# One pair of rows ahead in the conditioning, the squares' means inside the next product, u stored by group, 1088 columns

## The edit

In the opening, the sums of the third pair of rows are asked of TensorE before the first product, and those of the fourth after its second row. `gemm` takes a function `within`, called in the middle of the second and of the third chunk: the means of a key's or query's squares are computed there, during the next tile's product, and the line and its squares lie in a pair of buffers by parity. The scratch tensor of u is laid out by group, so that a store writes four runs of 128 values a partition and a load reads one run; the gated product is copied into rows of its own and stored in one run, with three rotating rows and a semaphore each, and the attention no longer waits for all of these stores. The third chunk of every product has 360 columns in place of 364. Some waits and semaphores are renamed or merged.

```diff
@@ -196,6 +196,7 @@
         ptb = put("ptb", [P, 3, 512], offset=o_ap + 4 * G * SEQ)
+        y_last = put("y_last", [P, 2, NT], offset=o_ap + 4 * G * SEQ + 12 * 512)
         o_kt = at[0]
...
@@ -269,7 +270,7 @@
         gate_d = nc.dram_tensor("gate_d", [3 * KT, P, NT], F32).ap()
-        u_d = nc.dram_tensor("u_d", [TT + 1, P, D], F32).ap()
+        u_d = nc.dram_tensor("u_d", [KT, P, (TT + 1) * P], F32).ap()
         q_d = nc.dram_tensor("q_d", [H, P, NT], F32).ap()
...
@@ -353,6 +355,9 @@
 
+        def width(c):
+            return min(CW, TOK - CW * c)
+
         def pieces(s):
...
@@ -410,10 +415,20 @@
         def y_place(g):
-            return st[:, g % 2, :]
+            return st[:, (4, 0, 1)[g % 3], :]
+
+        def y_out(g):
+
+            return y_place(g)[:, 0:TOK] if g < KT - 2 else y_last[:, g - (KT - 2), 0:TOK]
+
+        def y_sem(g):
+            return yb_st[g % 3 if g < KT - 2 else 0]
 
...
             return st[:, 2 + g % 2, :]
+
+        def pair_of(parity):
+            return stage(2 * parity), stage(2 * parity + 1)
 
...
@@ -947,7 +962,8 @@
                         act.wait_ge(tm_ev, e + 1)
-                        act.dma_start(u_d[t, 0:c, 512 * half:512 * (half + 1)], u_place(k)[0:c]).then_inc(u_st[k % 4], 16)
+                        act.dma_start(u_d[TU * half:TU * (half + 1), 0:c, P * t:P * (t + 1)].rearrange("g p c -> p g c"),
+                                      flat(u_place(k)[0:c], P)).then_inc(u_st[k % 4], 16)
                     else:
...
@@ -1036,20 +1052,32 @@
 
-            def qk_tile(n, s, idx):
+            def qk_out(n, s, idx, parity):
+                line, squares = pair_of(parity)
                 act.wait_ge(prod, n + 1)
                 round_next(n, s)
-                wait(act, qk_ok, idx)
-                nc.scalar.activation(chunks(stage(0)), product(s), ACT.Copy)
-                nc.scalar.activation(chunks(stage(1)), product(s), ACT.Square).then_inc(ev_act, 1)
-                for c in range(CH):
+                wait(act, qk_ok, idx - 1)
+                nc.scalar.activation(chunks(line), product(s), ACT.Copy)
+                nc.scalar.activation(chunks(squares), product(s), ACT.Square).then_inc(ev_act, 1)
+
+            def qk_logs(idx, parity, which):
+                _, squares = pair_of(parity)
+                for c in ((0, 1), (2,))[which]:
                     act.wait_ge(qk_mm, CH * idx + (c + 1))
-                    nc.scalar.activation(st[:, 2, CW * c:CW * (c + 1)], aux[:, c % 2, 0:CW], ACT.Ln,
+                    nc.scalar.activation(squares[:, CW * c:CW * (c + 1)], aux[:, c % 2, 0:CW], ACT.Ln,
                                          bias=eps[:, 0:1]).then_inc(qk_rt, 1)
+
+            def qk_root(idx, parity):
+                _, squares = pair_of(parity)
                 act.wait_ge(qk_rt, CH * idx + CH)
-                nc.scalar.activation(stage(3), stage(2), ACT.Exp, scale=-0.5).then_inc(qk_ri, 1)
-
-            act.wait_ge(tl_st, 48)
+                nc.scalar.activation(squares, squares, ACT.Exp, scale=-0.5).then_inc(qk_ri, 1)
+
+            def qk_norm(idx, parity):
+                qk_logs(idx, parity, 0)
+                qk_logs(idx, parity, 1)
+                qk_root(idx, parity)
+
+            act.wait_ge(out_dma, 16 * 5)
             for j in range(NKV):
...
@@ -1066,27 +1094,40 @@
 
+            def values_out():
+                act.dma_start(new_v_p[0, 0].rearrange("(t p) n d -> p t (n d)", p=P), vtok[:, 0:TT, :]).then_inc(out_dma, 16)
+                act.dma_start(new_v_s[0, 0].rearrange("j n d -> j (n d)"), vtok[0:DEC, TT + 1, :]).then_inc(out_dma, 16)
+
             act.wait_ge(vg_ok, TT + 1)
-            for j in range(NKV):
-                qk_tile(N_KV + NKV + j, (N_KV + NKV + j) % 2, j)
+            qk_out(N_KV + NKV, (N_KV + NKV) % 2, 0, 0)
             act.wait_ge(kv_ev, CH * NKV)
-            act.dma_start(new_v_p[0, 0].rearrange("(t p) n d -> p t (n d)", p=P), vtok[:, 0:TT, :]).then_inc(out_dma, 16)
-            act.dma_start(new_v_s[0, 0].rearrange("j n d -> j (n d)"), vtok[0:DEC, TT + 1, :]).then_inc(out_dma, 16)
+            values_out()
+            qk_norm(0, 0)
+            qk_out(N_KV + NKV + 1, (N_KV + NKV + 1) % 2, 1, 1)
+            qk_norm(1, 1)
+            qk_out(N_Q, N_Q % 2, NKV, 0)
             keys_out(0)
-            qk_tile(N_Q, N_Q % 2, NKV)
+            qk_norm(NKV, 0)
+            qk_out(N_Q + 1, (N_Q + 1) % 2, NKV + 1, 1)
             keys_out(1)
             query_out(0, 0)
-            qk_tile(N_Q + 1, (N_Q + 1) % 2, NKV + 1)
-            query_out(0, 1)
             with act.Fori(1, H // 2) as i:
                 for j in range(2):
-                    qk_tile(2 * i + (N_Q + j), (N_Q + j) % 2, 2 * i + (NKV + j))
-                    query_out(i, j)
+                    qk_norm(2 * i + (NKV + j - 1), 1 - j)
+                    qk_out(2 * i + (N_Q + j), (N_Q + j) % 2, 2 * i + (NKV + j), j)
+                    query_out(i, j - 1)
 
             def load_u(g):
-                act.dma_start(flat(u_back(g)[:, 0:SEQ], P), u_d[0:TT, :, P * g:P * (g + 1)].rearrange("t p c -> p t c"))\
-                    .then_inc(u_ld[g % 2], 16)
-                act.dma_start(u_back(g)[0:DEC, SEQ:SEQ + P], u_d[TT, 0:DEC, P * g:P * (g + 1)]).then_inc(u_ld[g % 2], 16)
+                act.dma_start(u_back(g)[:, 0:SEQ], u_d[g, :, 0:SEQ]).then_inc(u_ld[g % 2], 16)
+                act.dma_start(u_back(g)[0:DEC, SEQ:SEQ + P], u_d[g, 0:DEC, SEQ:SEQ + P]).then_inc(u_ld[g % 2], 16)
+
+            def last_logs():
+                qk_logs(NKV + H - 1, 1, 0)
+
+            def last_query():
+                qk_logs(NKV + H - 1, 1, 1)
+                qk_root(NKV + H - 1, 1)
+                query_out(H // 2 - 1, 1)
 
...
@@ -1102,29 +1143,27 @@
 
-            token_group(G_UB, {1: (u_prefetch,), 2: (first_queries,)})
+            token_group(G_UB, {0: (last_logs,), 1: (last_query, u_prefetch), 2: (first_queries,)})
             act.wait_ge(dist_ok, 3)
...
                 act.wait_ge(yt_tr, g + 1)
-                cols = vt[:, 0:TT, P * g:P * (g + 1)]
-                nc.scalar.activation(cols, flat(aux[:, :, :].rearrange("p h n -> p (h n)"), P), ACT.Copy)
-                nc.scalar.activation(vt[:, TT, P * g:P * g + DEC], acc[:, mix_slot(g), 2, 2 * P:2 * P + DEC], ACT.Copy)\
+                nc.scalar.activation(y_out(g)[:, 0:SEQ], aux[:, :, :].rearrange("p h n -> p (h n)"), ACT.Copy)
+                nc.scalar.activation(y_out(g)[:, SEQ:TOK], acc[:, mix_slot(g), 2, 2 * P:2 * P + DEC], ACT.Copy)\
                     .then_inc(yt_ev, 1)
...
                 act.wait_ge(yt_ev, g + 1)
-                act.dma_start(flat(yb_d[g, :, 0:SEQ], P), cols).then_inc(yb_st, 16)
-                act.dma_start(yb_d[g, :, SEQ:TOK], vt[:, TT, P * g:P * g + DEC]).then_inc(yb_st, 16)
+                act.dma_start(yb_d[g, :, 0:TOK], y_out(g)).then_inc(y_sem(g), 16)
 
...
             load_q(1)
-            act.wait_ge(out_dma, 16 * 4)
+            act.wait_ge(out_dma, 16 * 7)
 
...
@@ -1137,8 +1176,6 @@
                     i = FIRST[a] + b
-                    if i == 0:
-                        act.wait_ge(yb_st, 32 * KT)
                     if i % 2 == 0:
...
@@ -1208,6 +1245,8 @@
 
+            for k in range(3):
+                act.wait_ge(yb_st[k], (64, 32, 32)[k])
             act.wait_ge(o_lo, len(ATT))
...
@@ -1296,6 +1334,7 @@
 
+            own.mark(nc.vector.memset(acc[:, :, CH - 1, TOK - CW * (CH - 1):CW], 0.0))
             own.mark(nc.vector.memset(s_acc[:, :], 0))
...
@@ -1595,53 +1634,60 @@
 
-            def square_parts(idx):
+            def square_parts(idx, parity):
+                _, squares = pair_of(parity)
                 dve.wait_ge(ev_act, idx + (N_KV + NKV + 1))
-                nc.vector.tensor_copy(sq_hi[:, :], stage(1)).then_inc(qk_sq, 1)
+                nc.vector.tensor_copy(sq_hi[:, :], squares).then_inc(qk_sq, 1)
                 dve.wait_ge(qk_sq, 2 * idx + 1)
-                nc.vector.tensor_tensor(sq_lo[:, :], stage(1), sq_hi[:, :].bitcast(F32), ALU.subtract).then_inc(qk_sq, 1)
-
-            def scaled_qk(idx, out_pieces, gain):
+                nc.vector.tensor_tensor(sq_lo[:, :], squares, sq_hi[:, :].bitcast(F32), ALU.subtract).then_inc(qk_sq, 1)
+
+            def scaled_qk(idx, parity, out_pieces, gain):
+                line, root = pair_of(parity)
                 dve.wait_ge(qk_ri, idx + 1)
                 for out, a, b in out_pieces:
-                    ins = nc.vector.scalar_tensor_tensor(out, st[:, 0, a:b], gain, st[:, 3, a:b], ALU.mult, ALU.mult)
+                    ins = nc.vector.scalar_tensor_tensor(out, line[:, a:b], gain, root[:, a:b], ALU.mult, ALU.mult)
                 ins.then_inc(qk_ok, 1)
...
             def scaled_key(j):
-                scaled_qk(j, [(kT[:, j, 0:SEQ], 0, SEQ), (kT[:, j, SEQ + PAST:NKEY], SEQ, TOK)], par[:, R_GK:R_GK + 1])
+                scaled_qk(j, j, [(kT[:, j, 0:SEQ], 0, SEQ), (kT[:, j, SEQ + PAST:NKEY], SEQ, TOK)], par[:, R_GK:R_GK + 1])
 
...
 
```

(105 more changed lines are left out.)

## What the kernel has to compute

```python
def trunk_layer(x, c, q_pos, cache, W):
    mod = jax.nn.silu(c) @ W['w_ada'] + W['b_ada']
    sh1, sc1, g1, sh2, sc2, g2 = jnp.split(mod[:, None, :], 6, axis=-1)
    h = rms_norm(x, W['g_norm1']) * (1 + sc1) + sh1
    a_in, b_in, q, k, v, qi, ki, wi, gl = split_cols(h @ W['w_in'])
    ...
    z = jax.nn.gelu(b_in)
    u = z[..., :D_GMLP]
    vg = layer_norm(z[..., D_GMLP:], W['ln_v_g'], W['ln_v_b'])
    y_b = (u * spatial_gate(vg, W['w_s'], W['b_s'], L)) @ W['w_pb']   # 8 groups of 128 channels
    q = rms_norm(q.reshape(B, T, N_HEADS, HEAD_DIM), W['g_q'])
    k = rms_norm(k.reshape(B, T, N_KV, HEAD_DIM), W['g_k'])
    o = sparse_attention(q, k_all, v_all, qi, ki_all, wi, q_pos, topk, min(Q_BLOCK, T))
    m = gates[:, :, 0] * y_a + gates[:, :, 1] * y_b + gates[:, :, 2] * (o @ W['w_pc'])
    x = x + g1 * (m @ W['w_o'])
    h2 = rms_norm(x, W['g_norm2']) * (1 + sc2) + sh2
    return x + g2 * (jnp.square(jax.nn.relu(h2 @ W['w_1'] + W['b_1'])) @ W['w_2'] + W['b_2'])
```

## Baseline

| | |
|---|---|
| median of 3 runs | 2567.43 us (2566.47 to 2575.48) |
| the profiled execution | 2572.29 us, span 2570.4 us |
| busy, share of the span | TensorE 2412.6 us (94%), its weight loads 2211.1 us, VectorE 1240.7 us (48%), GpSimd 1171.2 us (46%), ScalarE 719.1 us (28%) |
| mean granted clock of TensorE | 0.976 of full speed |
| chain that ended last | TensorE 74%, issue 12%, VectorE 5%, GpSimd 4%, ScalarE 3%, DMA 2% |
| matmuls of 364 columns in full products (L1890) | 3408 + 1704 + 2160 + 1080 + 1536 + 768 = 10,656 |
| DMA | 252,503 packets, 228.97 MB, 89 GB/s over the span; 223,234 packets under 2 KB |

### One profiled run, no edit

One profiled execution on the slowest core, in us unless ns is written; L12 is line 12 of the kernel. 1 busy time (PEld: TensorE's weight loads), 2 busy tenths in 40 slices (PEclk: granted clock), 3 DMA queues, 4 the chain that ended last, 5 costly groups with the idle time before them and its releaser, 6 DMA issues.

```text
span 2570.4 us, 35623 instructions
## 1 busy us (share of the span) xinstructions
PE 2412.6 (94%) x13638; PEld 2211.1 (86%) x13638; DVE 1240.7 (48%) x2173; ACT 719.1 (28%) x940; POOL 1171.2 (46%) x583
## 2 busy tenths in 40 slices
PE   4889999999999999878999999996999999999999
PEld 3758999999987799744549999995999999999988
DVE  3269999999994332227762472215222212212212
ACT  3243222544324435536551221004110110110110
POOL 2411222888857411112324575556554454454452
PEclk9889999999999999988999999998999999999999
DMA  8011333322345312281005565410111011011012
GB/s 305 20 40 62 110 122 98 101 85 90 97 135 184 92 49 94 80 201 35 17 4 173 187 226 161 165 46 27 30 50 54 29 49 53 29 49 53 29 45 86
DMA packets 252503, 228.97 MB, mean 89 GB/s; under 512 B 13208, under 2 KB 223234, under 8 KB 252155
## 3 DMA queue, kind: packets, MB, share of 16 engines
q1 hardware_dynamic: 198528, 135.48, 17.8%
q10 hardware_dynamic: 53883, 92.29, 11.0%
HBM read 174.44 MB, written 53.30 MB: 89 GB/s over the span
## 4 chain that ended last, share of the span: by engine, by line
PE 74%; issue 12%; DVE 5%; POOL 4%; ACT 3%; DMA 2%; ACTq 0%; POOLq 0%; DVEq 0%
PE acc L1890 60%; PE acc L2060 7%; POOL wlo L655 1%; DVE mx L1690 1%; PE acc L2193 1%; PE acc L2168 1%; PE acc L1902 1%; PE aux L2180 1%; DVE probs L1686 1%; DVE st L1686 1%; DMA st<-in_w_dw_dram 1%; DMA x1T<-xT_d 1%; PE acc L1951 0%; POOL wlo L669 0%; ACT acc L808 0%
## 5 line engine op out<-in xcount | busy, mean ns | idle before, releaser
L1890 PE MATMUL acc<-xa,whi 128*128 128x364 f32 x3408 | 850.2, 331 | 2.6 <-POOL wlo L669 1.6
L1890 PEld LDWEIGHTS acc<-xa,whi 128*128 128x128 f32 x3408 | 605.5, 189 | 10.9 <-issue 6.7
L1890 PE MATMUL acc<-xa,wlo 128*128 128x364 f32 x1704 | 561.5, 330 | 0.0
L1890 PE MATMUL acc<-xb,whi 128*128 128x364 f32 x2160 | 535.7, 329 | 3.2 <-POOL wlo L618 3.2
L615 POOL TENSOR_TENSOR whi<-raw,one 128x512 fp32r<-128x512 f32 (+2 forms) x133 | 204.7, 1539 | 415.8 <-PE acc L1890 360.4
L1890 PE MATMUL acc<-xf,whi 128*128 128x364 f32 x1536 | 381.6, 329 | 6.3 <-issue 6.3
L1890 PEld LDWEIGHTS acc<-xb,whi 128*128 128x128 f32 x2160 | 383.6, 188 | 3.5 <-POOL wlo L618 3.5
L1890 PE MATMUL acc<-xb,wlo 128*128 128x364 f32 x1080 | 355.3, 329 | 0.0
L1890 PEld LDWEIGHTS acc<-xa,wlo 128*128 128x128 f32 x1704 | 321.8, 189 | 0.0
L669 POOL TENSOR_TENSOR wlo<-raw,whi 128x1024 fp32r<-128x1024 f32 x68 | 165.2, 2430 | 292.9 <-ACT whi L932 234.3
L1890 PEld LDWEIGHTS acc<-xf,whi 128*128 128x128 f32 x1536 | 273.8, 189 | 6.6 <-issue 6.6
(11 more groups left out here) (312 smaller groups left out, 2862.0 us busy)
## 6 DMA issues: line engine op xcount, KB each, us to landing
raw<-in_w_in_dram SPq DMA_DIRECT2D x88, 512.0 KB, 3.8
wmod<-in_w_ada_dram SPq DMA_DIRECT2D x32, 512.0 KB, 4.4
raw<-in_w_dram SPq DMA_DIRECT2D x32, 512.0 KB, 3.9
raw<-in_w_dram SPq DMA_DIRECT2D x64, 256.0 KB, 2.7
gate_d<-st ACTq DMA_DIRECT2D x24, 546.0 KB, 2.9
st<-gate_d ACTq DMA_DIRECT2D x24, 546.0 KB, 4.9
m_d<-st ACTq DMA_DIRECT2D x16, 546.0 KB, 3.6
st<-m_d ACTq DMA_DIRECT2D x16, 546.0 KB, 5.3
```

The lines of the kernel that those rows point to most:

```text
L1890: last = nc.tensor.matmul(acc[0:m, s, c, 0:CW], w[:, s, k, 0:m], x[:, half, k, CW * c:CW * (c + 1)], start=(k == 0 and p == 0), stop=(k == ...
```

## Measured

Run time went down by 1.3%.

The changed kernel takes 2538.15 us (2535.57 to 2542.15, 4 runs) where the kernel before takes 2567.14 us in the same comparison: a ratio of 0.9873, with a 95% interval from 0.9857 to 0.9890, or 29 us less. TensorE was busy for 2393.9 us (94%), at a mean granted clock of 0.981; the DMA packets went from 252,503 to 243,543 at the same 228.97 MB.

A forecast was written before the change was run, and what follows sets the result against it. TensorE, busy for 94% of the span, was taken to set the end nearly everywhere, so its removed idle time counts. Terms 11 + 0 + 4 + 9 + 5.5 gave 29 us off 2567.4: 2538 us, 2527 to 2551 in 8 cases of 10.

The forecast's parts named there:

- the opening: Opening: products for the sums one pair ahead, starts near 55.5, 62.8 and 68.1 us, the last 11 us earlier.
- The queries: Queries: means leave the gap, freeing some 0.5 us a tile, but squares needed at 6 us are ready at 6.5; nothing gained.
- Behind the last query: After the last query: TensorE waits 6.15 us; evacuation no longer stands behind the previous query's norm, 4 us come back.
- The gating: Gating: first group no longer waits (1.5 us), long-run loads and stores give 3.8 us a group, not 4.9; 9 us in all.
- The columns: Products: a third of 10,656 matmuls lose four columns; if time follows columns (0.0017 us each), 5 to 6 us.
- The way to slower: Ten products: squares far later than counted, idle and half clock, u's loads no quicker; 30 us back, about 2575 us; slower 0.02.

## Looking back

### Why the prediction was right in its sum, and where its steps missed

Predicted were 29 us less, 2538 us; measured were 2538.15 us. The sum is better than its terms, which erred both ways: in the traces the keys and queries lost 5.2 us where nothing was expected, and the opening, the stretch behind the last query and the columns each gave 1.5 to 4 us more than forecast. That these cancelled to within a microsecond is luck, the more so as the two profiled executions lie 35 us apart and the medians 29 us.

**The main cause: the opening.** Predicted were 11 us, from asking TensorE for the third pair's sums ahead of the first product, with ScalarE's work on the pairs of rows starting at 55.5, 62.8 and 68.1 us. It started at 55.41, 61.59 and 67.07 us, the last of them 12.5 us earlier than before, and the first full product started at 76.59 us instead of 89.11 us. With that order alone put back the kernel took 2550.06 us, 11.9 us more, and the first full product started at 90.80 us. The step was right. What came on top is the clock: the first pair's 18 matmuls took 3.1 us (from 56.21 to 59.30 us) instead of 4.3 us (54.74 to 59.08 us), at a clock that was no longer at half: the idle gaps of 4.6 to 4.7 us ahead of each pair are gone, the longest being 2.42 us now, and the next sums came that much sooner. The windows view of before and of after, from about 40 us to the first full product (length, busy time of TensorE, its weight loads, VectorE, ScalarE and GpSimd, then the granted clock and the DMA engines' share and rate):

```profile
40.42:89.11 48.69, 33.41 (x238) 22.82 (x237) 11.82 (x20) 23.80 (x32) 20.16 (x8) 0.79 0.42 148
```

```profile
40.86:76.59 35.73, 27.72 (x238) 18.63 (x236) 12.98 (x20) 23.48 (x32) 20.25 (x8) 0.95 0.55 201
```

The same 238 matmuls are busy for 27.7 us instead of 33.4 us.

**The queries: the step that missed.** The means of a query's squares moved from the gap between two products into the middle of the next one. Predicted was nothing gained or lost, by a count that had the squares ready at 6.5 us for a place 6 us into the product. They came 0.75 us late in six tiles (4.6 us of waiting), a little later than counted, and a tile then takes 13.95 us against 13.7 us before. What the count left out is VectorE's order at the first key: it scales the second key before it empties the first key's transposes, and TensorE waited 4.4 us. The step that failed is "I take that as nothing gained": the keys and queries lost 5.2 us. Moving the two places (means after 6 and after 3 rows of their chunks, where both stood at 4) and that one read-out removed the first wait and all but 0.4 us of the second at each key; the stretch took 135.5 us instead of 147.5 (142.4 before), and the kernel 2527.24 us, 10.9 us less than the changed one.

**Behind the last query: right mechanism, too small.** Predicted were 4 us of a 6.15 us wait of TensorE for ScalarE. The wait fell to 1.9 us, those 4 us, but the stretch fell by 7.8 us. 2.1 us of it are the same 127 matmuls at a better clock: the granted clock in the stretch rose from 0.91 to 1.00, as it had been at half for 6.8 us around the end of the long wait. The last 1.5 us are shorter waits that were not followed up one by one. With the keys' and queries' section put back whole the stretch took 41.0 us instead of 31.9, that of the keys and queries 5.6 us less, and the kernel 3.0 us more, which is within the noise of the medians. So the means' new place as a whole is a small gain, made of a loss of 5 us and a gain of 8 to 9.

**The gating: right sum, wrong split.** Predicted were 9 us: 1.5 us from the wait for all stores of u that the first group no longer has, and the rest from loads and stores in long runs, at 3.8 us a group instead of 4.9 us over seven groups. Measured were 9.7 us, 4.2 us up to the second group's transposes and 5.3 us in the pace of the six groups behind it (3.73 us each instead of 4.62 us). The prediction did not tell the loads of u from the store of the gated product y. With u laid out by token again, and so loaded in short runs, the kernel lost 4.7 us in its medians and 2.1 us in the gating, and the groups ran at 4.16 us; with only y's way back to DRAM as before (runs of 128 values, a second small store a group) it lost 7.9 us (5.4 us by the ratios) and 8.6 us in the gating, and the groups took 4.90 us, more than the 4.62 us of before, although u came in long runs. The loads wait behind y's store, which went from 6.8 us to landing to 4.4 us when it became one run; u's large load went from 4.6 to 3.4 us and its small one from 5.3 to 3.8 us, and with the old store alone they were back at 4.2 and 5.2 us. So the terms that were mis-sized are the first group's, 4.2 us instead of 1.5, and the pace, 5.3 us instead of 7.5; and of the "loads and stores in long runs" it is y's store that carries the pace, while the loads' run length adds about 0.4 us a group once the store is fast. The Trainium skill, in the page DMA: Bandwidth & Descriptors, section Queues, rings and completion order, says that each DMA engine takes the descriptors of a queue in ring order; the loads that slowed with the store ahead of them, on the same queue, agree with that.

**The columns: right, a little small.** Predicted were 5 to 6 us, at 0.0017 us for the four columns that each third chunk lost; for a third of 10,656 matmuls that price gives 6.0 us, and the share of four columns in the 0.166 us of a matmul 6.5 us, so the term was set low. With 364 columns back the kernel took 7.7 us more, and the MLP, at full clock throughout, 3.27 us for 1488 matmuls: 2.2 ns for four columns, or 7.8 us for all of them. The Trainium skill, in TensorE: Matmul & The Clock Gate, section "Wait — 56ns, not 53.3ns?", has back-to-back matmuls start N ÷ 2.4 GHz plus 2.5 ns apart, which gives an estimate of 1.7 ns for four columns. In these products the trace has a little more, 0.55 ns a column, and the measurement decides.

**The way to slower** that the prediction named, squares that come far later than counted and half clock behind each wait, did not happen: the waits were 0.75 us, and the granted clock stayed full through the queries but for one stretch of 3.4 us behind the 4.4 us wait.

What stays open: the parts put back one by one add up to 35 us (11.9, 3.0, 4.7, 7.7 and 7.9) where the whole change is 29 us. u's layout and y's store act on the same six groups, so their parts may overlap, and each ratio is known to about 0.2%, 5 us; which of the two makes the difference was not tried. The dropped waits in the gating were not put back alone.

### What to carry to other kernels

When work is slid into the middle of the next tile's product, count the whole loop, from the last slice of means through the engines that serve it to the next squares, and give it the room by placing the slices unevenly: here 1.5 us more room took away a wait that cost 1 us a tile. Then check every engine's program order for a step that now stands ahead of something the product waits for. Where loads look slow, look at the store ahead of them on the same queue before changing the loads' layout. A wait of 4 to 6 us on TensorE cost more than its length here: each of those looked at, three in the opening, one at the first key's transposes and one behind the last query, came with 3.4 to 6.8 us of clock granted at half. A reordering that removes such waits gains that too.

### What the runs showed of the hardware

A wait of 0.75 us in the middle of a product had cost 1.04 us a tile, as its removal showed (12.91 us instead of 13.95), 0.29 us more than the profile books as waiting. What the rest is was not looked for.

The issue of the second small store of 32 KB held ScalarE's queue for 1.5 to 2.7 us in the first six groups of the kernel before and for 0.60 us in the last two, with no load of u beside them, where the single store of 544 KB takes 0.33 to 0.43 us in the changed kernel. ScalarE then waited for TensorE in most groups all the same, so what this cost the kernel is not shown. Two lines of DMA issue, of before and of after, in the timeline:

```profile
1131.73 2.66 ACTq L1121 DMA_DIRECT2D yb_d<-vt  x1
```

```profile
1106.59 0.33 ACTq L1160 DMA_DIRECT2D yb_d<-st  x1
```

The granted clock was at half for 126 us of the profiled execution of before and for 97 us of that of after, in stretches that follow idle times of TensorE, such as the 4.6 us gaps of the opening before and the 4.44 us at the first key's transposes after; part of the difference between these two executions is that.
